# Banks of the projections, place of a pooling difference and of the z step in the mixer of a hybrid decoder layer

## What was changed

The first projection part of a slot moves from bank 2 to bank 7, the bank of the third part. In the products with W_o of blocks 29 to 31 the banks rotate over 7, 1 and 2. The pooling difference with index 2 moves from the end of every fourth slot into the slot behind it, ahead of the difference with index 3. The third part's values leave PSUM ahead of z instead of behind it. From slot 29 on, z of a block is taken one slot later, behind the mixT of the next block and the score maxima that follow it. For block 32 the values are added to their bias once for the attention, and the two output rows of k and v are made in slot 29, with a semaphore of their own.

```diff
@@ -153,6 +153,7 @@
         s.g_ev = sem("g_ev")
         s.g_mm = sem("g_mm")
         s.v_sb = sem("v_sb")
+        s.kv_rows = sem("kv_rows")
         s.v_mm = sem("v_mm")
         s.k_halo = sem("k_halo")
         s.d_bias = sem("d_bias")
@@ -434,7 +435,7 @@
 QKB = (3, 4)
 RING = (1, 2, 7)
 WOB = (1, 2)
-PARTB = (2, PTB, 7)
+PARTB = (7, PTB, 7)
 
 
 def super_of(B):
@@ -444,6 +445,17 @@
 def chunk_no(s, name):
 
     return 9 * (s - 1) + (FIRST_CHUNKS if s == 1 else CHUNKS).index(name)
+
+
+def wo_bank(p, half):
+    if p < 29:
+        return WOB[half]
+    return (PTB, PVB)[half] if p == NSLOT - 1 else (7, 1, 2)[(2 * (p - 29) + half) % 3]
+
+
+def late(p):
+
+    return p >= 29
 
 
 def v_column(B):
@@ -525,7 +537,7 @@
             st.ring[("v", B)] = bk
             claim(bk, s.v_sb, B)
         else:
-            bk, before = ring_bank(st, ("v", B), s.v_sb, B) if bk is None else take_bank(st, ("v", B), bk, s.v_sb, B)
+            bk, before = ring_bank(st, ("v", B), s.v_sb, B) if bk is None else take_bank(st, ("v", B), bk, *((s.kv_rows, 2) if B == 32 else (s.v_sb, B)))
             wait_bank(before)
         c0, c1 = (512, 768) if B == 32 else (640, 768)
         v0 = v_column(B)
@@ -612,7 +624,7 @@
             pe.wait_ge(s.mixT, p + 1)
         if p == 0 and half == 0:
             pe.wait_ge(s.wo_ready, 8)
-        bk, before = take_bank(st, ("wo", p, half), (WOB if p < NSLOT - 1 else (PTB, PVB))[half], s.z, 2 * p + half + 1)
+        bk, before = take_bank(st, ("wo", p, half), wo_bank(p, half), s.z, 2 * p + half + 1)
         wait_bank(before)
         for c in range(8):
             ins = pe.matmul(out=bank(t, bk), lhsT=t.mixT[:, c, :], rhs=t.W_o[:, c, half * 512:(half + 1) * 512],
@@ -972,12 +984,14 @@
         ps = bank(t, st.ring[("v", B)])[:, v_column(B):]
         if B > 12:
             dve.wait_ge(s.pv, POS[B - 11] + 1)
-        if B == 32:
-            step(dve.tensor_tensor(out=t.kv_out[:, 128:256], in0=ps[:, 128:256], in1=t.b_v[:], op=ALU.add))
-            step(dve.tensor_tensor(out=t.kv_out[:, 0:128], in0=ps[:, 0:128], in1=t.b_k[:], op=ALU.add))
-            dve.tensor_copy(out=t.v[B % 12][:], in_=t.kv_out[:, 128:256]).then_inc(s.v_sb, 1)
-        else:
-            dve.tensor_tensor(out=t.v[B % 12][:], in0=ps[:, 0:128], in1=t.b_v[:], op=ALU.add).then_inc(s.v_sb, 1)
+        c0 = 128 if B == 32 else 0
+        dve.tensor_tensor(out=t.v[B % 12][:], in0=ps[:, c0:c0 + 128], in1=t.b_v[:], op=ALU.add).then_inc(s.v_sb, 1)
+
+    def kv_rows():
+
+        ps = bank(t, st.ring[("v", 32)])
+        dve.tensor_tensor(out=t.kv_out[:, 128:256], in0=ps[:, 128:256], in1=t.b_v[:], op=ALU.add).then_inc(s.kv_rows, 1)
+        dve.tensor_tensor(out=t.kv_out[:, 0:128], in0=ps[:, 0:128], in1=t.b_k[:], op=ALU.add).then_inc(s.kv_rows, 1)
 
     def score(p, half, j):
 
@@ -1214,6 +1228,8 @@
             mixT(p - 1)
         if p + 1 < NSLOT:
             score(p + 1, 0, 1)
+        if p > 1 and late(p - 1):
+            z_out(p - 2)
         if norm_of_slot(p) is not None:
             a_scale(norm_of_slot(p))
         recip(p)
@@ -1221,9 +1237,13 @@
             diff(1, 1)
             diff(1, 2)
         if bi == 0:
+            if p > 0:
+                diff(super_of(B), 2)
             diff(super_of(B), 3)
         attn(p)
         sample(p)
+        if p == 29:
+            kv_rows()
         if p + 1 < NSLOT:
             score(p + 1, 1, 0)
             score(p + 1, 1, 1)
@@ -1238,15 +1258,14 @@
             g_mean(p - 1)
         if norm_of_slot(p) is not None:
             a_evac(norm_of_slot(p))
+        part(2)
+        if p > 0 and not late(p):
+            z_out(p - 1)
         if norm_after_slot(p) is not None:
             a_mean(norm_after_slot(p))
-        if p > 0:
-            z_out(p - 1)
-        if sn is not None and bi == 3:
-            diff(sn, 2)
-        part(2)
     last = NSLOT - 1
     mixT(last)
+    z_out(last - 1)
     g_mean(last)
     z_out(last)
 
@@ -1420,7 +1439,7 @@
         if p == POS[30]:
             pool.wait_ge(s.pp_sb, 1)
             pool.dma_start(out=d.pool_prompt, in_=t.pp_sb[0:15, :]).then_inc(s.out_p, 16)
-            pool.wait_ge(s.v_sb, 32)
+            pool.wait_ge(s.kv_rows, 2)
             pool.dma_start(out=d.k_prompt, in_=t.kv_out[:, 0:128]).then_inc(s.out_p, 16)
             pool.dma_start(out=d.v_prompt, in_=t.kv_out[:, 128:256]).then_inc(s.out_p, 16)
             st.out_p += 3
```

## The program it belongs to

```python
h = rms_norm(x, g_pre_mix)
q, k, v, u = mixer_projection(h, w_in, b_in)
attn = window_attention_prompt(q, k, v, sinks, slopes)   # window 128, 8 heads, sink logits
pool = multiscale_pool(u, 0, w_pool, pool_scale)         # trailing mean over 2/4/8/16 minus u, per group @ w_pool
mix = jnp.concatenate([rms_norm(attn, g_attn_out), rms_norm(pool, g_pool_out)], axis=-1) @ w_o
x = x + rms_norm(mix, g_post_mix)                        # z is the part that is added
up = rms_norm(x, g_pre_ffn) @ w_up
...                                                      # causal conv, gelu(gate) * value
x = x + rms_norm(a @ w_down, g_post_ffn)
return (x, k_all[:, -WINDOW:], v_all[:, -WINDOW:], u_all[:, -POOL_STATE:], ...)
```

## The kernel as it stood

| what | value |
| --- | --- |
| median of the runs | 1530.38 us |
| the profiled execution's own time | 1531.41 us |
| its span (slowest core; the cores lie between 1516.5 and 1530.4) | 1530.4 us |
| TensorE busy (matmul) | 1396.9 us, 91% |
| VectorE, ScalarE, GpSimd busy | 65%, 52%, 35% |
| TensorE's share of the chain that ended last | 76% |
| TensorE busy, 420 to 500 us | 72.5 of 80 us |
| TensorE busy, 500 to 560 us | 40.4 of 60 us |
| granted TensorE clock, 500 to 520, 520 to 540, 540 to 560 us | 0.84, 0.91, 0.78 |
| first FFN matmul on the chain | 574.15 us |

### Its profile

The page is one execution under the profiler, slowest core; times in us unless marked ns, Lnnn a source line. Parts: engine busy times, 40 slices in busy tenths (PEclk is TensorE's granted clock), DMA queues, the critical chain, the costliest instruction groups (busy, mean ns, idle before and its releaser), DMA issues.

```text
span 1530.4 us, 27937 instructions; the slowest of 8 cores (1516.5 to 1530.4 us)
## 1 busy us (share of the span) xinstructions
PE 1396.9 (91%) x8546; PEld 706.2 (46%) x8546; DVE 988.3 (65%) x1934; ACT 796.5 (52%) x1795; POOL 528.6 (35%) x619
## 2 busy tenths in 40 slices
PE   2686989898889669989999999999999999999997
PEld 2343555454545334444444444444445445444453
DVE  3565686677778647836846746746756756755871
ACT  1555676677778546625634634634634634634531
POOL 1334243354554434323322322323322322332321
PEclk9888899999999889999999999999999999999999
DMA  8599252567955469941031031031031031022004
GB/s 239 185 213 209 66 125 43 153 121 138 166 109 74 68 94 168 182 104 28 1 83 28 1 83 28 1 83 24 5 81 22 9 74 27 11 57 36 15 5 66
DMA packets 46498, 123.40 MB, mean 81 GB/s; under 512 B 13601, under 2 KB 23039, under 8 KB 46032
## 3 DMA queue, kind: packets, MB, share of 16 engines
q0 software_dynamic: 21584, 53.84, 23.9%
q1 hardware_dynamic: 24548, 67.68, 16.1%
q10 hardware_dynamic: 220, 0.09, 0.0%
HBM read 104.99 MB, written 54.24 MB: 104 GB/s over the span
## 4 chain that ended last, share of the span: by engine, by line
PE 76%; DVE 6%; issue 6%; POOL 4%; DMA 3%; ACT 3%; DVEq 0%; SPq 0%; POOLq 0%; ACTq 0%
PE ps L1591 40%; PE ps L1608 19%; PE ps L518 5%; PE ps L618 5%; DMA y_prompt<-z 2%; POOL win L1320 1%; ACT P L804 1%; DVE z L1056 1%; POOL win_tmp L1320 1%; PE ps L567 1%; POOL stat L1267 1%; DVE attn_sb L1013 1%; DMA x<-xp 1%; DVE mx L991 1%; PE ps L1577 1%
## 5 line engine op out<-in xcount | busy, mean ns | idle before, releaser
L1772 DVE SCALAR_TENSOR_TENSOR cc<-ps,cwb,cc 128x510 f32<-128x510 f32 x704 | 482.5, 743 | 162.8 <-ACT cc L1684 160.7
L1591 PE MATMUL ps<-xT,W_up 128*128 128x512 bf16 x2176 | 472.4, 379 | 1.2 <-DVE x1nT_m L1761 0.7
L1684 ACT ACTIVATE cc<-ps,cwb 128x510 f32<-128x510 f32 x352 | 274.2, 779 | 300.8 <-PE ps L1591 294.9
L1896 POOL TENSOR_TENSOR a_sb<-cc,cc 128x510 bf16<-128x510 f32 x176 | 225.8, 1283 | 432.9 <-ACT cc L1691 432.9
L1591 PEld LDWEIGHTS ps<-xT,W_up 128*128 128x128 bf16 x2176 | 212.6, 98 | 258.0 <-issue 2.2
L1608 PE MATMUL ps<-W_dn,a_sb 128*128 128x512 bf16 (+1 forms) x1408 | 308.6, 379 | 0.0
L1608 PEld LDWEIGHTS ps<-W_dn,a_sb 128*128 128x128 bf16 (+1 forms) x1408 | 149.7, 107 | 146.4 <-issue 1.3
L804 ACT ACTIVATE P<-ps,nm 128x256 bf16<-128x256 f32 (+2 forms) x264 | 121.1, 476 | 98.1 <-DVE nm L995 98.0
L1267 POOL TENSOR_TENSOR stat<-stat,mhalf 128x1 f32<-128x1 f32 (+1 forms) x103 | 66.6, 646 | 274.3 <-DVE stat L415 273.8
L518 PE MATMUL ps<-xT,W_in 128*128 128x512 bf16 x576 | 141.9, 392 | 14.9 <-DVE z L1056 13.8
L618 PE MATMUL ps<-W_o,mixT 128*128 128x512 bf16 x528 | 135.4, 403 | 21.8 <-DVE mixT L1043 21.7
(11 more groups left out here) (205 smaller groups left out, 1482.9 us busy)
## 6 DMA issues: line engine op xcount, KB each, us to landing
y_prompt<-z POOLq DMA_DIRECT2D x56, 512.0 KB, 5.7
x<-xp SPq DMA_DIRECT2D x32, 512.0 KB, 7.4
x_in<-y_prompt SPq DMA_DIRECT2D x28, 512.0 KB, 3.9
W_up<-w_up POOLq DMA_DIRECT2D x16, 384.0 KB, 7.1
W_dn<-w_down POOLq DMA_DIRECT2D x2, 2816.0 KB, 67.6
W_up<-w_in SPq DMA_DIRECT2D x8, 640.0 KB, 6.3
W_up<-w_o SPq DMA_DIRECT2D x8, 512.0 KB, 7.1
y_prompt<-z POOLq DMA_DIRECT2D x8, 504.0 KB, 5.5
```

What stands on the lines that cost most here:

```text
L1591: ins = pe.matmul(out=bank(t, bk), lhsT=up_weights(t, hv, j, c), rhs=t.x1nT[:, c, :], start=(c == 0), stop=(c == 7))
L1684: act.activation(out=t.cc[k % 2][hv][:, 0:WOUT], in_=bank(t, GV[k % 2][hv])[:, 2:512], func=AF.Identity, bias=t.cwb[:, ch, 3:4], scale=t.c ...
L1772: dve.scalar_tensor_tensor(out=c, in0=bank(t, GV[k % 2][hv])[:, i:i + WOUT], scalar=t.cwb[:, hv * NJ + j, i:i + 1], in1=c, op0=ALU.mult, o ...
L1896: pool.tensor_tensor(out=t.a_sb[:, j, 0:WOUT], in0=c[0][:, 0:WOUT], in1=c[1][:, 0:WOUT], op=ALU.mult).then_inc(s.a_mul, 1)
```

## A guess before measuring

The change was to act in the mixer alone, where mixT stands behind z on VectorE. Terms 1 + 2.5 + 4 + 1.5 - 2 = 7 us, 6.5 us after overlaps, gave 1524 us, between 1517 and 1530 us.

## Timing with the edit

About level: a run takes 0.48% less time than it did.

Over 20 runs each, the median fell from 1531.82 us to 1524.09 us. In a few executions of any of these kernels the cores of one die, sometimes of both, show a lower granted clock and the time is about 5% or more longer; the ratios and all medians from here on leave these out. Without them the medians are 1531.3 and 1523.7 us, and the ratio is 0.9952, with a 95% interval from 0.9940 to 0.9964: 7.3 us of 1530.4, the interval from 5.5 to 9.2 us. The profiled execution after has a span of 1523.9 us on its slowest core (1513.2 to 1523.9 us over the cores, median 1517.4 us; before, 1516.5 to 1530.4 us, median 1522.2 us).

The account below looks back on a forecast made before the run.

Parts of the forecast that it names:

- five terms: Mixer: body 1 us, slot 28 2.5 us, three slots behind 4 us, the end 1.5 us, less 2 us for late rows.
- the new bank of the first projections gives little back: Body: of TensorE's 13.8 us of waits for z little comes back, since the wait moves from z to mixT.
- The way to a slower time: First projections wait for bank 7, about 0.3 us in each of 28 slots, 8 us: 1533 us; slower had 0.05.
- The body: Mixer body: 1 us saved; the moved difference brings mixT forward 0.68 us in one slot of four, but is paid back.
- Slot 28: Difference and k and v rows stand 2.9 us between z and the next maxima; some 2.5 us come back.
- z one slot later: Slots behind 28: about 4 us in three slots and 1.5 us at the end, against about 2 us of cost.
- The queue that the cost was put down to: Last slots: z ahead of the reciprocal, whose denominator follows z's store; with late k and v rows about 2 us.
- the FFN only starts earlier or later: FFN behind the mixer: it keeps TensorE busy and should only start earlier or later.

## Afterwards

### Why the prediction was right

The forecast was 1524 us, between 1517 and 1530 us, out of five terms that add up to 7 us, put at 6.5 us for overlaps. The measured median is 1524.09 us over all executions (1523.7 us over those that the ratio counts), and the ratio of 0.9952 is 7.3 us. The main cause of the gain is the end of the mixer, where VectorE's order sets when TensorE may go on: the stretch over the last five slots (from the mixT of slot 27 to that of slot 32, medians of the cores) fell from 69.3 to 64.1 us, 5.1 us. With 1.2 us in 14 slots of the body and 1.7 us given back behind the mixer, the traces place 4.6 us (1223.3 to 1218.7 us from the mixT of slot 13 to the end of the kernel). That the total came within 1 us of the forecast is in part luck: the terms of the forecast were a little too high in sum, the cost in the FFN was not among them, and some 2.7 us of the gain lie where no term points.

- **That the new bank of the first projections gives little back: right in the body.** TensorE's 13.8 us of waits for z turned into waits for mixT, which stands behind z on the same in-order engine. With that bank alone put back, the waits for z were 14.3 us again, the waits for mixT fell from 21.3 to 6.6 us, and 14 slots of the body took 189.6 us instead of 189.5 us; the time of the whole kernel, 1525.3 us against 1523.7 us with overlapping intervals, is too coarse to add to this. The way to a slower time that the forecast named, that first projections wait about 0.3 us for the shared bank, shows as 0.28 us in one slot and 0.9 us in all between 60 and 520 us, not as 8 us. The Trainium skill says in the page "PSUM — Partial Sum Buffer", section "Engine vs sequencer instructions", that VectorE's queue is a strict FIFO; the traces agree: z starts at 508.06 us and mixT, which stands behind it, at 511.01 us.
- **The body, forecast at 1 us for all slots: 1.2 us in 14 of them.** The slots in front of which the pooling difference stood became 0.62 to 0.71 us shorter, which is the difference's 0.68 us, and the slots that now carry it give part back; the step from slot 24 to 25 grew from 13.03 to 13.59 us. No run isolated the moved difference, nor the third part's values ahead of z.
- **Slot 28, forecast at 2.5 us: 2.8 us**, 17.10 to 14.33 us. This is the largest single piece. The pooling difference, the k and v rows with the engine's wait of 0.46 us for its own earlier step between them, and the copy of the values took 2.9 us between z and the next maxima. With these steps alone put back in slot 28, it took 17.2 us again, and the kernel 1525.1 us against 1523.7 us, with overlapping intervals.
- **z one slot later, forecast at 4 us in three slots and 1.5 us at the end, less 2 us, so 3.5 us net: 2.4 us net in the mixer.** Against the kernel before, the three steps from the mixT of slot 28 to that of slot 31 gained 0.7 us, where 4 less 2 us were forecast, and the last step 1.9 us. With z alone back in its own slot, the last five slots took 66.6 us instead of 64.1 us, and the kernel 1526.5 us against 1523.7 us, with overlapping intervals. The queue that the cost was put down to was right: in slots 30 to 32 the reciprocal waits 1.9 us for denominators that GpSimd sums behind the store of z, and TensorE then waits 1.7, 2.1 and 1.8 us for the attention output. With the denominators ahead of the store the kernel took 1521.1 us, a ratio of 0.9942 (0.9912 to 0.9972); on cores with a granted clock of 0.92 and 0.93 the five slots took 59.2 us instead of 62.9 us, and at 0.76 they were as long as without that edit.
- **That the FFN only starts earlier or later: wrong.** Behind the mixT of slot 32 the kernel takes 964.3 us instead of 962.6 us, as TensorE waits up to 2.9 us for W_down's transfer on five cores and the granted clock dips to 0.76 for some 7 us on the others. With z back in its own slot it is 962.6 us again. So of the late z's 2.4 us the traces leave 0.5 us at the end of the kernel.
- **What the sum left out besides is the clock.** With the denominators ahead of the store, the four slots from 28 to 32 took 44.9 us on one core at a granted clock of 0.92 and 50.7 us on another core of the same execution at 0.76. The eight matmuls of the first product with W_o take 1.89 us at 2.4 GHz and 3.57 us at 1.2 GHz.

What remains open: the first 13 slots of the mixer vary too much from core to core to say what the change does there, and the metric is the slowest core, which fell by 6.5 us in the profiled executions where the median core fell by 4.8 us. So the 7.3 us add up from 5.1 us at the end of the mixer and 1.2 us in the body, less 1.7 us behind it, and about 2.7 us that no trace places. Each trace is one execution.

### What to carry to other kernels

When a wait of TensorE is taken away by giving it another buffer, look at what it waits for next: where that stands behind the same step on the same in-order engine, only the wait's name changes. The pieces worth moving are those that stand in that engine's order between the last result and the one that TensorE needs, above all where it has no other work to fill the time. When a step is put later, check each engine that waits for it in order: here a store behind z held the denominators, which nothing but the queue tied to it. And measure to the end of the kernel, not to the end of the part that was changed: here 1.7 of 5.1 us were lost again behind it. Where the clock differs between cores, compare cores at a like clock.

### What the runs showed of the hardware

TensorE's granted clock in the last slots differs from core to core of one execution. With the denominators ahead of the store it lay between 0.76 and 0.92 for the same work, and that is worth 5.8 us of about 50. What the edit saved differs with the clock: 3.7 us between cores at 0.92 and 0.93, and nothing between cores at 0.76 and 0.77. In the changed kernel the median over slots 28 to 32 was 0.80; with the longer wait put back in slot 28 it was 0.91, and the four slots behind took 1.3 us less, so that a step which costs 2.86 us in its slot cost 1.6 us over the stretch. Three cores of the changed kernel had that high clock without the wait, so that it is not shown that the wait raised it. The row levels fit two clocks: a product of eight matmuls takes 1.89 us or 3.57 us, with mixed values such as 2.70 us between. The Trainium skill names these two levels, 1.2 and 2.4 GHz, in "TensorE: Matmul & The Clock Gate", section "What's actually happening", and says that the point at which a kernel's first matmuls speed up varies from run to run; here the level varies, late in the kernel, between the cores of one execution as well. What in a slot's pattern decides for the higher level was not tried.
